# Decoder layer with routed experts: stored rows hold x over its norm, scale and shift are applied when turned rows are copied

### What does this kernel compute?

```python
h = modulate(x, norm_ffn_w, shift2, scale2)      # rms_norm(x, w) * (1 + scale) + shift
x = x + gate2 * moe_ffn(h, ...)

def moe_ffn(h, ...):                             # 512 tokens, D = 1024, 32 experts, 4 for each token
    logits = h @ w_router + b_router
    top_v, top_e = top_k(logits, 4)
    top_w = softmax(top_v)
    # tokens sorted by expert, in blocks; for each block xb of expert e:
    gu = xb @ w_gate_up[e] + b_gate_up[e]        # 1024 x 2048
    gate = minimum(gu[:, 0::2], 7.0)
    up = clip(gu[:, 1::2], -7.0, 7.0)
    y = ((up + 1.0) * gate * sigmoid(1.702 * gate)) @ w_down[e] + b_down[e]
    # rows of y times top_w are added to their tokens' rows
```

### What does the change do?

The stored rows are now x times 1/norm only, written by ScalarE straight from x for all four groups of 128 tokens. The gain and the shift are applied in the job loop, by the copies from PSUM into `xT`, where a feature is a partition and both are one value for each partition: four instructions of 96 columns on each engine in place of one of 384. The products on VectorE and GpSimd that made h2 are gone. The addition of one to the odd bias columns is done by ScalarE in the split (high part) and by VectorE in the subtraction (low part), in two instructions each where one was. The softmax shares are computed after the list of tokens' one-hot factors and not ahead of the counts. The first four loads of the second expert are issued at the start of `phase_experts`. The wait for the `b_down` loads moves from VectorE to SyncE.

```diff
         @block.sync   # phase_route
...
-                sp.dma_start(g.b_down[N_EXP * t:N_EXP * t + N_EXP, :], g.a["b_down"][0]).then_inc(bias_in, 16)
+                sp.dma_start(g.b_down[N_EXP * t:N_EXP * t + N_EXP, :], g.a["b_down"][0]).then_inc(down_in, 16)
...
-                sp.wait_ge(*(pool if t >= 2 else vec).at(f"s{t}"))
+                sp.wait_ge(*act.at(f"xr{t}"))
                 sp.dma_start(g.h2_rows[P * t:P * t + P, :], h2[:, t, :]).then_inc(g.h2_out, 16)
             for k in ks[4:]:
                 load_up(g, sp, k, slice(0, 1), k)
-            sp.wait_ge(*vec.at("tab"))
+            sp.wait_ge(down_in, 16 * NT)
+            sp.wait_ge(g.h2_out, 16 * NT)
             sp.wait_ge(*pe.at("lgT"))
-            sp.wait_ge(g.h2_out, 16 * NT)
-            second = sp.value_load(g.table[0:1, 2:3], min_val=0, max_val=N_EXP - 1)
-            for k in range(SPARE):
-                load_up(g, sp, UP + k, bass.ds(second, 1), k)
         @block.gpsimd
...
-            for t in ts[1:]:
-                po.tensor_tensor(h2[:, t, :], g.x[:, t, :], g.mod[:, 2, :], ALU.mult).then_inc(*pool(f"g{t}"))
-            for t in ts[2:]:
-                po.wait_ge(*act.at(f"xr{t}"))
-                po.tensor_tensor(h2[:, t, :], h2[:, t, :], g.mod[:, 1, :], ALU.add).then_inc(*pool(f"s{t}"))
-            po.wait_ge(*pool.at("s3"))
         @block.scalar
...
-            for t in ts[2:]:
-                sc.wait_ge(*pool.at(f"g{t}"))
-                sc.activation(h2[:, t, :], h2[:, t, :], ACT.Copy, scale=rstd[:, t:t + 1]).then_inc(*act(f"xr{t}"))
-            sc.wait_ge(*vec.at("bias_up"))
-            sc.copy(g.bias[:, :, :], g.bias_raw[:, :, :]).then_inc(*act("bias_hi"))
+            for t in ts:
+                sc.activation(h2[:, t, :], g.x[:, t, :], ACT.Copy, scale=rstd[:, t:t + 1]).then_inc(*act(f"xr{t}"))
+            sc.wait_ge(bias_in, 16 * (2 + 2 * G))
+            sc.copy(pairs(g.bias)[:, :, 0], pairs(g.bias_raw)[:, :, 0]).then_inc(*act("bias_even"))
+            sc.activation(pairs(g.bias)[:, :, 1], pairs(g.bias_raw)[:, :, 1], ACT.Identity, bias=g.ones[:, 0:1]).then_inc(*act("bias_hi"))
         @block.vector
...
-            ve.wait_ge(bias_in, 16 * (2 + 2 * G + NT))
-            up = g.bias_raw[:, :, :].rearrange("p s (n a) -> p (s n) a", a=2)[:, :, 1]
-            ve.tensor_scalar(up, up, 1.0, None, ALU.add).then_inc(*vec("bias_up"))
-            ve.tensor_tensor(h2[:, 0, :], g.x[:, 0, :], g.mod[:, 2, :], ALU.mult).then_inc(*vec("g0"))
             ve.wait_ge(*pe.at("lgT"))
             ve.tensor_copy(logitsT, ps[0][:, :]).then_inc(*vec("lgT"))
...
-            for t in range(2):
-                ve.wait_ge(*(pool.at("g1") if t else vec.at("g0")))
-                ve.scalar_tensor_tensor(h2[:, t, :], h2[:, t, :], rstd[:, t:t + 1], g.mod[:, 1, :], ALU.mult, ALU.add).then_inc(*vec(f"s{t}"))
-            ve.wait_ge(*act.at("ex3"))
-            then(ve.reciprocal(inv, total), "inv")
...
             ve.wait_ge(*pe.at("count"))
...
+            ve.wait_ge(*act.at("ex3"))
+            then(ve.reciprocal(inv, total), "inv")
+            then(ve.tensor_tensor(g.prob[:, :, :], ex, inv.unsqueeze(2).broadcast_to([P, NT, TOP_K]), ALU.mult), "prob")
+            share = g.prob[:, :, :].rearrange("p t k -> p (t k)")
+            then(ve.tensor_copy(g.prob_hi[:, :], share), "prob_hi")
+            ve.tensor_tensor(g.prob_lo[:, :], share, g.prob_hi[:, :].bitcast(F32), ALU.subtract).then_inc(*vec("prob_lo"))
...
-                ve.tensor_tensor(g.bias[at, :, :], g.bias_raw[at, :, :], g.bias[at, :, :].bitcast(F32), ALU.subtract).then_inc(*vec(f"bias_lo{i}"))
+                raw, hi = pairs(g.bias_raw)[at], pairs(g.bias)[at]
+                ve.tensor_tensor(hi[:, :, 0], raw[:, :, 0], hi[:, :, 0].bitcast(F32), ALU.subtract).then_inc(*vec(f"bias_lo{i}0"))
+                ve.scalar_tensor_tensor(hi[:, :, 1], raw[:, :, 1], 1.0, hi[:, :, 1].bitcast(F32), ALU.add, ALU.subtract).then_inc(*vec(f"bias_lo{i}1"))
         @block.sync   # phase_experts
...
+            second = sp.value_load(g.table[0:1, 2:3], min_val=0, max_val=N_EXP - 1)
+            for k in range(SPARE):
+                load_up(g, sp, UP + k, bass.ds(second, 1), k)
             last = last_job(sp)
...
             def features_copy():   # ScalarE
-                return sc.copy(g.xT[:, 0:4, :], turn_bank[0][:, 0:4 * CAP].rearrange("p (k n) -> p k n", k=4))
+                for k in range(4):
+                    mm = sc.activation(g.xT[:, k, :], turn_bank[0][:, CAP * k:CAP * k + CAP], ACT.Identity, scale=g.mod_cols[:, 1, k:k + 1], bias=g.mod_cols[:, 0, k:k + 1])
+                return mm
...
             def features_copy():   # VectorE
-                return ve.tensor_copy(g.xT[:, 4:8, :], turn_bank[1][:, 0:4 * CAP].rearrange("p (k n) -> p k n", k=4))
+                for k in range(4, KD):
+                    mm = ve.tensor_scalar(g.xT[:, k, :], turn_bank[1][:, CAP * (k - 4):CAP * (k - 4) + CAP], g.mod_cols[:, 1, k:k + 1], g.mod_cols[:, 0, k:k + 1], ALU.mult, ALU.add)
+                return mm
```

More of the change, by code:

```diff
@@ L1710, in phase_route @@
         pe = g.steps(ctx, "f_pe", names("h{}", KD) + ["c", "cb", "lgT", "lg", "count", "rank", "js", "base", "tok", "prob_of", "table", "total"])
-        act = g.steps(ctx, "f_act", ["std"] + [f"h{k}" for k in ks[1::2]] + ["ones_b", "later_b", "xr2", "xr3", "bias_hi"] + names("ex{}", NT))
-        vec = g.steps(ctx, "f_vec", ["ss"] + [f"h{k}" for k in ks[0::2]] + ["rstd", "merge", "c", "bias_up", "g0", "lgT", "lg0", "lg"]
-                      + names("max{}", NT) + names("mi{}", NT) + ["idx", "neg", "choice", "mask", "mask2", "later4", "s0", "s1", "inv", "prob", "prob_hi", "prob_lo",
+        act = g.steps(ctx, "f_act", ["std"] + [f"h{k}" for k in ks[1::2]] + ["ones_b", "later_b"] + names("xr{}", NT) + ["bias_even", "bias_hi"] + names("ex{}", NT))
+        vec = g.steps(ctx, "f_vec", ["ss"] + [f"h{k}" for k in ks[0::2]] + ["rstd", "merge", "c", "lgT", "lg0", "lg"]
+                      + names("max{}", NT) + names("mi{}", NT) + ["idx", "neg", "choice", "mask", "mask2", "later4",
                          "b0", "b1", "b2", "b3", "b4", "part", "whole", "spread", "base", "rank", "placed", "place", "place_i", "slot_i", "job_i", "slot_f", "job_f"]
                       + [f"{x}{h}" for h in range(2) for x in ("in_slot", "in_job", "in_tok")]
-                      + ["in_hi", "js", "jg", "goal", "tok", "in_lo", "je", "lt", "table", "bias_lo0", "bias_lo1", "tab", "nb", "prob0", "prob_of"])
-        pool = g.steps(ctx, "f_pool", ["pick0", "pick1", "pick2", "no_slot", "x_slot", "g1", "g2", "g3", "s2", "s3", "chosen", "w1", "w2", "weight"])
-        bias_in = g.sem(ctx, "bias_in")
+                      + ["inv", "prob", "prob_hi", "prob_lo", "in_hi", "js", "jg", "goal", "tok", "in_lo", "je", "lt", "table", "bias_lo00", "bias_lo01", "bias_lo10", "bias_lo11", "tab", "nb", "prob0", "prob_of"])
+        pool = g.steps(ctx, "f_pool", ["pick0", "pick1", "pick2", "no_slot", "x_slot", "chosen", "w1", "w2", "weight"])
+        bias_in, down_in = g.sem(ctx, "bias_in"), g.sem(ctx, "down_in")
+        pairs = lambda x: x[:, :, :].rearrange("p s (n a) -> p (s n) a", a=2)
         wide = lambda x: x.unsqueeze(3).broadcast_to([P, NT, TOP_K, N_EXP])
@@ L1939, in _ @@
                 ve.tensor_tensor(g.in_job[:, at, :], in_job[:, at, :], goal[:, at].unsqueeze(2).broadcast_to([P, n, JOBS]), ALU.mult).then_inc(*vec(f"in_tok{h}"))
+            ve.wait_ge(*act.at("ex3"))
[4 more added lines that the diff above has]
+            ve.tensor_tensor(g.prob_lo[:, :], share, g.prob_hi[:, :].bitcast(F32), ALU.subtract).then_inc(*vec("prob_lo"))
             def shares(a, part):
                 return ve.tensor_tensor(g.in_prob[:, :, a, :], in_job, part[:, :].bitcast(F32).unsqueeze(2).broadcast_to([P, units, JOBS]), ALU.mult)
+            ve.wait_ge(*vec.at("prob_lo"))
             shares(0, g.prob_hi).then_inc(*vec("in_hi"))
@@ L2045, in rest_of_turn @@
                     load_down(g, sp, down_slot(q), bass.ds(e, 1), q, raw_in[down_slot(q)])
+            second = sp.value_load(g.table[0:1, 2:3], min_val=0, max_val=N_EXP - 1)
+            for k in range(SPARE):
+                load_up(g, sp, UP + k, bass.ds(second, 1), k)
             last = last_job(sp)
-            rest_of_turn(0, sp.value_load(g.table[0:1, 1:2], min_val=0, max_val=N_EXP - 1), sp.value_load(g.table[0:1, 2:3], min_val=0, max_val=N_EXP - 1))
+            rest_of_turn(0, sp.value_load(g.table[0:1, 1:2], min_val=0, max_val=N_EXP - 1), second)
             for i, (t, n) in enumerate(bias_units[NT:]):
```

### What does the profiler show before the change?

How to read it: one execution, slowest core, us unless ns; L and a number is a source line. 1 busy time by engine, 2 the same in 40 slices (tenths; PEclk the granted TensorE clock), 3 DMA queues, 4 the chain that set the end, 5 groups by cost and what they waited for, 6 DMA issues and landing times.

```text
span 1785.4 us, 42866 instructions
## 1 busy us (share of the span) xinstructions
PE 1670.8 (94%) x18494; PEld 866.4 (49%) x18494; DVE 561.3 (31%) x1269; ACT 318.1 (18%) x707; POOL 180.4 (10%) x255
## 2 busy tenths in 40 slices
PE   5999897689999947999999999999999999999997
PEld 2444895366488933334434434434434434434433
DVE  3679444664134564112112112112112112112111
ACT  3142322455122320000100100100100100100100
POOL 4000610101000031000000000100100100100100
PEclk9999999799999977999999999999999999999998
DMA  9950000401131267999999999999999999999991
GB/s 343 346 192 1 3 4 3 171 1 48 47 141 48 95 250 289 362 381 398 381 397 397 386 385 400 378 392 398 382 393 393 387 393 398 385 387 400 385 380 46
DMA packets 98343, 489.58 MB, mean 274 GB/s; under 512 B 15131, under 2 KB 17240, under 8 KB 48997
## 3 DMA queue, kind: packets, MB, share of 16 engines
q1 hardware_dynamic: 88326, 471.06, 66.5%
q0 software_dynamic: 7504, 16.80, 4.2%
q10 hardware_dynamic: 2448, 0.78, 0.2%
HBM read 478.87 MB, written 19.28 MB: 279 GB/s over the span
## 4 chain that ended last, share of the span: by engine, by line
PE 61%; DVE 0%; issue 0%; POOLq 0%; ACT 0%; DVEq 0%
PE bank L2086 37%; PE bank L2097 18%; PE bank L2071 1%; PE bank L2110 1%; PE bank L2077 1%; PE bank L2098 1%; PE bank L2087 1%; PE bank L2120 0%; DVE sb_y L2279 0%; POOLq L1978 0%; DVE sb_mod L2270 0%; ACT sb_wT L2197 0%; DVE sb_mod L2264 0%; DVEq L2010 0%; PE bank L2136 0%
## 5 line engine op out<-in xcount | busy, mean ns | idle before, releaser
L2086 PE MATMUL bank<-sb_w_raw,sb_xT 128*32 128x512 f32 x4608 | 669.8, 595 | 1.8 <-ACT sb_wT L2197 1.1
L2087 PE MATMUL bank<-sb_w_raw,sb_xT 128*32 128x512 f32 x1536 | 669.3, 595 | 0.0
L2086 PEld LDWEIGHTS bank<-sb_w_raw,sb_xT 128*32 128x32 f32 x4608 | 186.4, 110 | 457.3 <-issue 454.9
L2097 PE MATMUL bank<-sb_w_raw,sb_aT 128*32 128x256 f32 x4608 | 339.6, 381 | 2.0 <-DVE sb_aT L2260 2.0
L2098 PE MATMUL bank<-sb_w_raw,sb_aT 128*32 128x256 f32 x1536 | 339.2, 381 | 0.0
L2097 PEld LDWEIGHTS bank<-sb_w_raw,sb_aT 128*32 128x32 f32 x4608 | 188.5, 110 | 131.7 <-DVE sb_y L2279 2.3
L2264 DVE TENSOR_SCALAR sb_mod<-bank 128x256 f32<-128x256 f32 x96 | 40.5, 422 | 628.5 <-ACT sb_mod L2185 628.5
L2098 PEld LDWEIGHTS bank<-sb_w_raw,sb_aT 128*32 128x32 f32 x1536 | 166.8, 110 | 0.0
L2087 PEld LDWEIGHTS bank<-sb_w_raw,sb_xT 128*32 128x32 f32 x1536 | 166.5, 110 | 0.0
L2185 ACT ACTIVATE sb_mod<-bank 128x256 f32<-128x256 f32 x96 | 29.9, 384 | 657.9 <-PE bank L2087 657.9
L2279 DVE SCALAR_TENSOR_TENSOR sb_y<-bank,sb_prob_now,sb_mod 96x256 f32<-96x256 f32 x96 | 40.4, 474 | 236.3 <-PE bank L2098 236.3
(11 more groups left out here) (451 smaller groups left out, 1930.2 us busy)
## 6 DMA issues: line engine op xcount, KB each, us to landing
sb_w_raw<-in_w_gate_up_dram SPq DMA_DIRECT2D x256, 1024.0 KB, 7.2
sb_w_raw<-in_w_down_dram SPq DMA_DIRECT2D x128, 1024.0 KB, 7.9
sb_ring<-in_w_in_dram SPq DMA_DIRECT2D x7, 2048.0 KB, 10.0
sb_x<-in_ada_w_dram SPq DMA_DIRECT2D x8, 1024.0 KB, 8.9
sb_mod<-in_ada_w_dram SPq DMA_DIRECT2D x8, 1024.0 KB, 9.3
sb_ring<-in_ada_w_dram SPq DMA_DIRECT2D x3, 2048.0 KB, 14.0
sb_x<-in_x_dram SPq DMA_DIRECT2D x2, 2048.0 KB, 12.5
sb_ring<-in_w_out_dram SPq DMA_DIRECT2D x2, 2048.0 KB, 7.6
```

Of the source, the lines that this page charges most:

```text
L2086: te.matmul(up_bank[r][at, :], g.xT[:, k, at], g.w_raw[:, s, 512 * r:512 * r + 512], start=False, stop=last)
L2087: mm = te.matmul(up_bank[r][CAP:P, :], g.xT[:, k, STRIP * r:STRIP * r + STRIP], g.w_raw[:, s, 512 * G:2048], start=False, stop=last)
L2097: te.matmul(down_bank[j][at, 0:256], g.aT[:, k, at], g.w_raw[:, s, 1024 * r + 256 * j:1024 * r + 256 * j + 256], start=first, stop=last)
```

### How long did it take before?

| what | value |
|---|---|
| median of 3 runs | 1791.43 us (1789.66 to 1793.88) |
| profiled execution, its own time | 1787.32 us |
| span of the profiled execution | 1785.4 us |
| TensorE matmul busy | 1670.8 us (94%) |
| VectorE busy | 561.3 us (31%) |
| ScalarE busy | 318.1 us (18%) |
| GpSimd busy | 180.4 us (10%) |
| mean granted TensorE clock | 0.972 of full speed |
| share of the chain that ended last, up matmuls (L2086) | 37% |
| the same, down matmuls (L2097) | 18% |
| HBM traffic over the span | 279 GB/s |

### What was predicted before the run?

From 684 us TensorE's expert matmul chain bounds the kernel, and inside routing VectorE's serial work does. Terms: 6.3 + 2.3 - 0.25 + 2.6 - 0.4 - 0.2 = 10.35 us, so 1781 us, range 1776.5 to 1786.

### What happened to the run time?

Run time went down by 0.6%.

The changed kernel took 1779.95 us (median of 4 runs, 1778.37 to 1785.03) against 1791.90 us for the kernel before (4 runs beside it): a ratio of 0.994, 95% interval 0.9919 to 0.9962. The prediction was 1781 us, so the sum came out well; its terms for the end of routing and for the copies did not.

The account below looks back on a forecast made before the run.

Parts of the forecast that it names:

- the end of routing: Barrier ending routing: it waits for SyncE's load issue until 679.26 us, VectorE done at 676.57; moving loads gains about 2.6 us.
- the copies: Job loop: four short copies for one of 0.56 us cost about 0.2 us each at first and second job, nothing later.
- logits copied as soon as the router matmuls end: Routing, VectorE: bias wait, bias addition and row product leave the queue ahead of the logits copy; 6.3 us gained.
- scale-and-shift products and shares out of the way of the counts: Routing, VectorE: two products of 2.46 us and about 0.7 us of share arithmetic leave; counts ready at 653.73; about 2.3 us gained.
- shares computed just ahead of the list of rows: Routing, VectorE: share arithmetic returns just before the token list is read, where VectorE idled 0.48 us; 0.25 us paid back.
- VectorE's last part: End of VectorE's routing work: four bias subtractions in place of two cost 0.2 us.
- barrier, with the second expert's loads behind it: End of routing: the barrier waits for SyncE's issue of these loads; putting them behind it gains about 2.6 us.
- four copies for one, at the first job: Expert phase, first job: four short copies replace one of 0.56 us, costing about 0.2 us.
- the same at the second job: Expert phase, second job: four short copies in place of one cost about 0.2 us again.
- The second term: Routing, VectorE: scale-and-shift products and share arithmetic no longer run ahead of the counts; about 2.3 us gained.
- its way to a slower kernel: First job: gathered rows or first expert's weights meet on DMA queues, arrive over 10 us late; about 1793 us; slower: 0.03.

Follow-up runs that it names:

- second trace: The changed kernel run once more with no edit, beside the kernel before: 1779.97 us (5 runs), ratio 0.9943.

### Why was the prediction right, and where it was not?

The main cause of the gain is that VectorE no longer waits for the bias and multiplies rows ahead of the router's logits, and no longer applies scale and shift ahead of the counts (how many tokens each expert has). With all of the change but the moved loads, the stretch from routing's first transpose to the first up matmul fell from 51.60 to 43.26 us; the whole change has 42.16 to 43.09 us there, and the 1,100 us behind it are the same (1100.81 us before, 1100.98 after). That the logits and the counts give this gain is read from the traces; no run puts back one of them alone. The forecast of 1781 us met a measured 1779.95 against 1791.90 before. Term by term, from the trace of before and two traces of the changed kernel, each timed from routing's first transpose:

| term of the sum | predicted | measured | measured, second trace |
|---|---|---|---|
| logits copied as soon as the router matmuls end | +6.3 us | +6.39 us | +6.39 us |
| scale-and-shift products and shares out of the way of the counts | +2.3 | +3.26 | +3.27 |
| shares computed just ahead of the list of rows | -0.25 | -0.26 | -0.26 |
| VectorE's last part: four bias subtractions for two | -0.2 | +0.51 | -0.39 |
| barrier, with the second expert's loads behind it | +2.6 | -0.71 | +1.12 |
| four copies for one, at the first job | -0.2 | -0.68 | -0.69 |
| the same at the second job | -0.2 | -0.35 | -0.95 |
| sum | +10.35 | +8.16 | +8.49 |

**The logits, the row products and the shares: right.** The chain was VectorE's, as read. The second term came out larger because TensorE turned the logits in 1.08 us where it had taken 1.92: before, it had idled 7.2 us ahead of them and its granted clock was 0.50 (1.2 GHz); now it idled 0.81 us and the clock was 1.00 (2.4 GHz). That gave 0.84 us (VectorE's wait fell from 2.08 to 1.24 us).

**VectorE's last part: by luck of the execution.** The subtractions cost more than forecast, 5.08 us for four against 3.96 us for two. But a product of 64 columns that had taken 1.84 us, ending 0.1 us after a GpSimd product (671.89 and 671.79 us), took 0.22 us in the first trace of the changed kernel, where it ran ahead of GpSimd's gather. In the second trace it ran beside the gather and the product again and took 1.83 us, and the term came out at -0.39 us. The Trainium skill, in "SBUF — State Buffer", section "SBUF: two separate sides", says that a VectorE instruction with two inputs in SBUF and a GpSimd instruction that reads SBUF exclude each other for the whole instruction; 1.84 and 1.83 against 0.22 us agree with that.

**The end of routing: this step failed.** Routing ends with a barrier that opens when every engine is through. The prediction took its time as the later of SyncE and VectorE, and gave the whole 2.6 us between them to the change. SyncE was indeed the last before: with the loads moved and nothing else changed, the stretch fell from 51.60 to 48.77 us. But the other terms, which pull VectorE's end forward by 9.90 us (9.01 in the second trace), bring the landing of the first job's rows forward by only 4.8 to 5.8 us. Their gather is issued 8.1 to 9.4 us sooner, but it now shares the queues with 4 MB of weights and takes 8.8 to 9.1 us from issue to landing, 5.5 before. The stored rows that it reads lie in the queues behind 4 MB more (landing 13.2 to 17.2 us after issue, 2.6 to 4.7 before); that held the gather up by about 1.3 us in the first trace and not in the second. GpSimd's drain, with which its queue ends routing, lasted until the gather landed, 676.5 us, while VectorE was through at 672.9. So the moved loads were worth 0.2 to 1.1 us beside the rest of the change. With the first expert's last four loads also moved behind the barrier, the gather landed in 4.5 us, VectorE was the last again, and the stretch fell to 39.72 us, 2.4 to 3.4 us under the changed kernel: the missing gain was there. The prediction had this meeting of rows and weights as its way to a slower kernel, over 10 us late; it happened at a smaller size.

**The copies: the mechanism was right, the size was not.** In the job loop they cost nothing, as forecast: from 760 to 1500 us both traces show 8846 matmuls. At the first job the first up matmul waits for ScalarE's and VectorE's copies. These are ScalarE's copy and the first up matmul, first of before, then of after:

```profile
683.29 0.48 ACT L2175 COPY sb_xT<-bank 128x384 f32<-128x384 f32 x1 [31.20 <-PE bank L2071]
684.59 1.08 PE L2086 MATMUL bank<-sb_w_raw,sb_xT 128*32 128x512 f32 x3 [0.70 <-issue]
```

```profile
680.35 1.40 ACT L2168 ACTIVATE sb_xT<-bank,sb_mod_cols 128x96 f32<-128x96 f32 x4 [28.08 <-PE bank L2063]
682.32 1.08 PE L2078 MATMUL bank<-sb_w_raw,sb_xT 128*32 128x512 f32 x3 [1.37 <-ACT sb_xT L2168]
```

The profile puts the wait of after down to ScalarE, but ScalarE was through at 681.75 us. VectorE's copies ended at 682.22 us, and at 684.49 us before; the matmul began 0.10 us later in both. So VectorE's copy sets the time, as the prediction had it, and its four instructions of 96 columns with a scale and a shift took 1.23 us where one of 384 had taken 0.56: 0.67 us more, and not 0.2. At the second job TensorE's wait for them grew by as much, from 3.05 to 3.71 us. That row of the table also holds how long the granted clock stayed at 0.50 after the first up matmul: 3.7 us before, 3.1 and 4.3 us in the two traces of the changed kernel.

**How the total came so close:** in part by luck. The medians differ by 9.9 to 12.0 us in two measurements, the stretch by 8.5 to 9.4 us. With the 8.2 to 8.5 us of the terms alone the changed kernel would have been at about 1783.5 us, inside the range too. What lies between the two differences is within the interval (7.9 to 12.7 us); no trace gives it a cause, and it stays open. The stages ahead of routing are the same instructions, yet routing began at 632.88 and 632.99 us in the two profiled executions with the old routing and at 634.46 to 639.23 us in the four with the new; with the medians further apart than the stretches, this is no sign of a cost of the change, but no run settles it. The part behind the first up matmul took 1097.85 to 1101.62 us in the six.

### What carries over to other kernels?

At a barrier, write down when each engine is through, its DMAs included, and give to a change only the distance to the second last; then ask whether the change itself moves that one. Work that is pulled forward meets what already ran there: here earlier stores and a gather met weight loads that had cost nobody anything. Where stages ahead of the changed one vary from run to run, compare positions in the trace from a fixed instruction and not whole spans. And where two engines end close together, compare the ends of both with the start of what waits for them; the releaser that the profile names can be the one that was done first.

### What did the runs show of the hardware?

- GpSimd's drain at the end of a block lasted until the indirect DMA that it had issued landed, in each trace where that came after its last instruction: 676.5 and 676.4 us, 675.0 and 674.9, 670.4 and 670.3. Where the gather had landed before GpSimd's last instruction ended, the drain took 1.2 to 2.0 us. So the wait for a gather can sit in a barrier, with no wait for it in the program.
- Stores of 512 KB that landed in 2.6 to 4.7 us with no load just ahead of them took 13.2 to 17.2 us behind four loads of 1 MB. Loads issued behind them did not matter (13.3 to 16.4 us without).
- One ScalarE copy from PSUM of 384 columns took 0.48 us; four of 96 columns with a scale and a shift for each partition took 1.40 us.
- Four VectorE copies of 96 columns with a scale and a shift took 1.23 us, one of 384 columns 0.56 us. TensorE turned the logits in 1.92 us at a granted clock of 0.50, behind 7.2 us of idling, and in 1.08 us at 1.00, behind 0.81 us.
- A VectorE product of 128x64 took 0.22 us alone and 1.83 to 1.84 us beside a GpSimd gather and product.
